# A decoder layer on eight cores: the second norm's transposes ahead of the qk groups, kC's transposes in a feed-forward tick

**Profile.** One profiled execution on the slowest core, in us unless ns is written; L12 is line 12 of the kernel. 1 busy time (PEld: TensorE's weight loads), 2 busy tenths in 40 slices (PEclk: granted clock), 3 DMA queues, 4 the chain that ended last, 5 costly groups with the idle time before them and its releaser, 6 DMA issues.

```text
span 4126.7 us, 64776 instructions; the slowest of 8 cores (4111.1 to 4126.7 us)
## 1 busy us (share of the span) xinstructions
PE 3692.3 (89%) x18765; PEld 1590.8 (39%) x19126; DVE 1991.7 (48%) x4132; ACT 1941.5 (47%) x3910; POOL 29.1 (1%) x48
## 2 busy tenths in 40 slices
PE   5675798998999998998989899998999999998988
PEld 2222343343344444333344444443344444443333
DVE  1322556464365546364365646455364646445342
ACT  1222444646544454646544454645544454645631
POOL 1000000000000000000000000000000000000000
PEclk7777899999999999999999999999999999999989
DMA  9599745452355545352354445253354535344243
GB/s 186 129 178 171 141 143 144 123 152 84 113 156 153 152 134 153 119 158 82 106 155 152 150 137 166 87 172 95 103 164 141 166 123 154 103 143 120 87 133 133
DMA packets 486894, 563.50 MB, mean 137 GB/s; under 512 B 29231, under 2 KB 448383, under 8 KB 486564
## 3 DMA queue, kind: packets, MB, share of 16 engines
q1 hardware_dynamic: 458052, 533.30, 43.1%
q0 software_dynamic: 28512, 26.04, 5.5%
HBM read 548.63 MB, written 61.90 MB: 148 GB/s over the span
## 4 chain that ended last, share of the span: by engine, by line
PE 70%; DVE 10%; DMA 6%; issue 6%; ACT 5%; SPq 1%; DVEq 0%; ACTq 0%
PE ps L792 27%; PE ps L828 19%; PE ps L953 7%; PE ps L932 4%; PE ps L799 4%; DMA s_wslot<-wb_in 2%; DMA s_arena<-w_ada 2%; PE ps L941 2%; DMA s_wslot<-wb_out 2%; PE ps L818 2%; DVE s_rp L1316 2%; PE ps L752 1%; ACT s_Pt L1141 1%; DVE s_x L1322 1%; DVE s_qBz L1363 1%
## 5 line engine op out<-in xcount | busy, mean ns | idle before, releaser
L792 PE MATMUL ps<-s_hT,s_wslot 128*128 128x512 bf16 x5487 | 1293.8, 384 | 78.9 <-DMA s_wslot<-wb_in 35.3
L1141 ACT ACTIVATE s_Pt<-ps,s_nbias 128x512 bf16<-128x512 f32 (+3 forms) x1280 | 728.0, 621 | 470.7 <-PE ps L932 239.6
L828 PE MATMUL ps<-s_wslot,s_arena 128*128 128x512 bf16 x3998 | 922.5, 379 | 5.2
L792 PEld LDWEIGHTS ps<-s_hT,s_wslot 128*128 128x128 bf16 x5632 | 542.6, 99 | 708.8 <-issue 114.5
L828 PEld LDWEIGHTS ps<-s_wslot,s_arena 128*128 128x128 bf16 x4096 | 397.9, 98 | 458.7 <-issue 0.2
L1425 DVE TENSOR_TENSOR s_arena<-s_arena 128x512 bf16<-128x512 bf16 x512 | 217.6, 425 | 734.4 <-ACT s_arena L1155 733.1
L1155 ACT ACTIVATE s_arena<-ps 128x512 bf16<-128x512 f32 x512 | 304.4, 595 | 443.4 <-PE ps L792 441.2
L799 PE MATMUL ps<-s_wslot,s_hT 128*128 128x512 bf16 x1502 | 351.4, 390 | 30.4 <-DMA s_wslot<-wb_in 28.6
L953 PE MATMUL ps<-s_Pt,s_Vint 128*128 128x512 bf16 (+3 forms) x1224 | 335.1, 351 | 22.1 <-issue 9.4
L1403 DVE TENSOR_TENSOR s_Pt<-s_Pt,s_Mown 128x256 bf16<-128x256 bf16 (+1 forms) x512 | 127.9, 256 | 344.6 <-ACT s_Pt L1141 331.3
L818 PE MATMUL ps<-s_wslot,s_attnT 128*128 128x512 bf16 x996 | 239.5, 392 | 60.9 <-DMA s_wslot<-wb_out 48.8
(11 more groups left out here) (161 smaller groups left out, 3066.8 us busy)
## 6 DMA issues: line engine op xcount, KB each, us to landing
s_wslot<-wb SPq DMA_DIRECT2D x256, 1024.0 KB, 6.4
s_wslot<-wb_in SPq DMA_DIRECT2D x96, 1024.0 KB, 6.7
s_R<-x SPq DMA_DIRECT2D x128, 512.0 KB, 9.2
s_wslot<-wb_out SPq DMA_DIRECT2D x32, 1024.0 KB, 10.1
out<-s_x SPq DMA_DIRECT2D x64, 512.0 KB, 11.9
s_arena<-w_ada SPq DMA_DIRECT2D x8, 2048.0 KB, 20.1
wb<-w_ff POOLq DMA_DIRECT2D x16, 1024.0 KB, 56.8
s_x<-w_ada SPq DMA_DIRECT2D x4, 2048.0 KB, 20.0
```

The costliest lines, as they stand in the source:

```text
L792: mm = e.matmul(ps[k][:, :], lhsT=wv(sl)[:, kc, c0:c0 + 128], rhs=hT[w][:, kc, :], start=(kc == 0), stop=(kc == 7))
L828: mm = e.matmul(ps[k][:, :], lhsT=uT[:, fc, tt * 128:(tt + 1) * 128], rhs=wv(sl)[:, fl, :], start=(fc == 0), stop=(fc == 31), skip_group_c ...
L1141: e.activation(out=Pt[:, (2 * st + par) % NPT, lo:TB], in_=ps[k][:, lo:TB], func=AF.Exp, bias=nbias[:, h:h + 1], scale=1.0).then_inc(free[ ...
```

**Old kernel.**

- time, median of 3 runs: 4124.22 us (4123.23 to 4127.82)
- time of the profiled execution: 4128.56 us
- its span on the slowest core: 4126.7 us (cores: 4111.1 to 4126.7)
- granted TensorE clock, mean: 0.952
- TensorE busy (PE): 3692.3 us, 89%
- VectorE busy (DVE): 1991.7 us, 48%
- ScalarE busy (ACT): 1941.5 us, 47%
- chain that ended last: PE 70%, DVE 10%, DMA 6%, issue 6%, ACT 5%

**Reference program.**

```python
# x (32, 2048, 1024) float32; one layer; every norm is followed by a shift and a scale from c
h = modulate(rmsnorm(x, g_mix), shift_a, scale_a)
gq, gk, gv, gr, gg, mq, mk, mv = split(h @ w_in)        # 4 GLA heads, 8 MoBA heads
log_a = log_sigmoid(gg @ w_gla_gate + b_gla_gate) / 16
# GLA, chunked: b is the running sum of log_a in a chunk
att = tril((q * exp(b - b_ref)) @ (k * exp(b_ref - b)).T)
o = att @ v + (q * exp(b)) @ state
state = decay * state + (k * exp(b_last - b)).T @ v
o_gla = rmsnorm(o) * silu(gr)
# MoBA: softmax attention over the own block of 256 keys and the top 3 earlier ones
o_moba = moba_mixer(mq, mk, mv, rel_bias)
x = x + gate_a * (concat(o_gla, o_moba) @ w_out)
h = modulate(rmsnorm(x, g_mlp), shift_m, scale_m)
x = x + gate_m * (square(relu(h @ w_ff1)) @ w_ff2)      # 4096 wide
out = rmsnorm(x, g_final)
```

**Modification.** The second norm's transposes are put ahead of the four `qk` groups in the list; before, they stood behind them. `kct` leaves the front and is put into the second tick (t = 1), with banks of the ring `G` in place of `A`. All of GLA's steps come two ticks later. The order of each engine's work follows from the list; no item is added or removed.

```diff
     for _k, _t in GLA_STEPS:
-        GLA_AT.setdefault(7 * _c + _t, []).append((_c, _k))
+        GLA_AT.setdefault(7 * _c + _t + 2, []).append((_c, _k))
...
                 if i == 2:
                     self.take(("bb", n), "A")
                     add(("bb", n))
+            if prev:
+                self.tp(f, 1, 0, None)
+                self.tp(f, 1, 1, None)
             s = self.wslot(("in", 0, 512))
             for i in range(4):
                 self.group("qk", n, i, s)
-            if prev:
-                self.tp(f, 1, 0, None)
-                self.tp(f, 1, 1, None)
-            for hb in range(2):
-                self.take(("kct", n, hb), "A")
-            add(("kct", n))
         else:
             for half in range(2):
                 self.tp(f, 1, half, None)
...
                 if i * MTICKS // nu == t:
                     units[i]()
+            if here and t == 1:
+                for hb in range(2):
+                    self.take(("kct", n, hb), "G")
+                add(("kct", n))
             if here:
                 for cc, k in GLA_AT.get(t, ()):
                     self.gla(n, k, 4 * n + cc)
```

**Estimate beforehand.** TensorE was taken to bound the kernel, standing still at the end of a block's front. Gains of 8 x 1.5 + 7 x 2.5, about 30 us, gave 4095 us, range 4070 to 4120.

**After the run.** The kernel needs nearly the same time, 0.38% less.

| | before | after |
|---|---|---|
| time, median of 7 runs | 4127.8 us | 4112.26 us |
| the profiled execution: time, span of the slowest core | 4128.56, 4126.7 us | 4112.26, 4110.5 us |
| granted TensorE clock, median core of each die | 0.953, 0.953 | 0.957, 0.957 |
| TensorE busy | 3692.3 us | 3684.3 us |

The ratio is 0.9962 (95% interval 0.9949 to 0.9974): the change makes the kernel faster by 0.38%, 15.7 us.

What follows compares the result with a forecast made beforehand.

Steps and rivals of the forecast that it cites:

- That the wait would only be exchanged: At the second norm's transposes: most of the 84.3 us wait stays, now for gr and gv banks, about 2.3 + 3.5 us a block.
- Blocks of much attention (T = 2 and 3): First feed-forward group starts 3.1 us earlier, 2.1 only moved work; 1.0 us gained, up to 1.0 more if warm; 8 x 1.5.
- the work moved behind it: Behind the first feed-forward group: kC's transposes, 1.06 us, and GLA's two first steps, an estimated 1.0, together 2.1 us.
- Blocks of less attention (T = 0 and 1): VectorE lags less at the last gv there, so each block gains an estimated 2 to 3 us; summed as 7 x 2.5.
- the forecast's path: After qk: the first P.V takes qk's banks 2 and 3, waits for VectorE until about 1885, then feed-forward starts near 1885.5.
- The low clock as the way to a slower kernel: New idle stretches leave four qk groups at low clock: about 4 us a block lost, 4150 us in all; slower 0.08.

**Why the direction was right and the size wrong.**

**The main cause.** The second norm's transposes wait as long as they did: 84.3 us for the banks of `qk` before, 85.4 us for the banks of `gr` and `gv` after. The last `gv` is read about 7.3 us after TensorE has made it (21.7 against 14.4 us from the first `gr` group on), for two reasons: ScalarE and VectorE start on `gr` some 8 us after TensorE, since they are at work on the second norm until then, and they pass each further group back and forth in 3.0 us or more. The gain of 15.7 us (ratio 0.9962) is what is left when one wait is exchanged for another: VectorE's `qk` products, 7.8 us a block, now overlap TensorE's `qk` groups and the first scores, and less of the work that follows runs at the low clock. On the slowest core of each profile TensorE is busy for 8.0 us less with the same work (3692.3 and 3684.3 us) and idle for 8.2 us less. With a second buffer for the sigmoid, which shortens that chain to 2.0 us a group and changes no arithmetic, the changed kernel took 4067.93 us, and the waits fell from 85.4 to 52.1 us.

**That the wait would only be exchanged** was right. Forecast were idle times of about 2.3 and 3.5 us a block in place of 5.6; measured were 2.53 and 3.88 in the block that was looked at.

**Blocks of much attention (T = 2 and 3): right in sum, in part by luck.** Forecast 8 x 1.5 = 12 us; measured 4 x 0.50 + 4 x 2.35 = 11.4, so neither kind gained the 1.5 us. In the block of T = 3 that the forecast was worked out on, the first feed-forward group starts 1.6 us earlier, not 3.1: counted from the first `gr` group it was at 36.97 us and is at 35.39. The four `qk` groups behind the new gap take 8.4 us instead of 7.1, partly at the low clock, and VectorE ends them 1.2 us later than forecast. In return that feed-forward group took 1.05 us less, as the forecast allowed for, and the work moved behind it costs 1.3 us at full clock (0.61 us for kC's transposes, some 0.7 for GLA's two first steps), not 2.1.

**Blocks of less attention (T = 0 and 1): the step that failed.** The prediction had VectorE less late at the last `gv` there and estimated 2 to 3 us for each, 7 x 2.5 = 17.5 us. By the medians it is as late in every kind of block (21.6 to 22.1 us after the first `gr` group began). Three blocks of T = 1 gained 1.2 us each, and the three of T = 0 gained nothing. What stands in the way there is the place of the banks, which the ring gives out differently to each kind: the forecast's path, on which the first P.V takes the last two banks of `qk`, is that of T = 2 and 3. With T = 0 the first scores come right behind `qk`, take two of its banks, and in every such block wait 0.30 and 0.94 us for VectorE's second and third `qk` group. With T = 1 the first feed-forward group waits 1.4 us for the third; there the gain comes with a wait that went with kC's transposes, 1.49 us of the scores for a bank that they had held. That a different order of the banks would free these waits was not tried.

The estimate had been read from one block of T = 0, which was an exception. There TensorE had waited 3.40 us for weights ahead of `gr`, and ScalarE came to `gr` 3.8 us after TensorE (2127.08 against 2123.26) instead of some 8, so that the last `gv` was read at 17.7 us. Of the 24 blocks of T = 0 on all cores six were read before 21 us. These are its rows, and the wait of another block of T = 0, all of the kernel before:

```profile
2113.41 10.02 PE L818 MATMUL ps<-s_wslot,s_attnT 128*128 128x512 bf16 x32 [3.40 <-DMA s_wslot<-wb_out]
...
2123.26 10.52 PE L799 MATMUL ps<-s_wslot,s_hT 128*128 128x512 bf16 x47
...
2127.08 0.60 ACT L1064 ACTIVATE s_sig<-ps 128x512 f32<-128x512 f32 x1
...
2148.77 1.05 PE L779 MATMUL ps<-s_cb,s_arena 128*128 128x128 bf16 x16 [3.31 <-DVE s_arena L1368]
```

```profile
3091.68 1.87 PE L779 MATMUL ps<-s_cb,s_arena 128*128 128x128 bf16 x16 [6.48 <-DVE s_arena L1368]
```

17.5 - 3.6 = 13.9 us of the 30 forecast are missing through this term, and nearly all of the error. (The seventh block, the first of T = 1, could not be compared.)

**The low clock as the way to a slower kernel** was real and too large. The prediction feared that the new idle stretches would leave the four `qk` groups at the low clock, at 4 us a block. After the 3.88 us gap the second half of the transposes takes 1.86 us at a granted clock of 0.50, 1.2 GHz, and of the four `qk` groups only the first part runs at it. With TensorE kept busy through that gap by matmuls whose result is thrown away, the changed kernel took 4094.18 us (ratio 0.9924), so the low clock behind this gap costs 16 to 18 us, some 1.2 us a block. The Trainium skill, "TensorE: Matmul & The Clock Gate", section "What's actually happening", names two levels of the clock, 1.2 and 2.4 GHz; the trace agrees, with 0.50 and 1.00 in these stretches.

**Neither part does it alone.** With the transposes moved and kC's transposes left behind `qk`, the kernel took 4186.74 us (1.0143): it waits 82.0 us for `gr` and `gv`, and 50.8 us more at kC's transposes for the last `qk` product. With kC's transposes and GLA's steps moved alone it took 4139.24 us (1.0052, interval 0.9981 to 1.0123): the old wait stays, 88.9 us, and by the traces its blocks are 13 us longer in all. Moving kC's transposes is what hides VectorE's work on `qk`, and only once the second norm's transposes no longer wait for it. What the two ticks that GLA comes later do by themselves was not tried.

**To carry to other kernels.**

Before an item is moved away from a wait, find what will release it in its new place: here the banks in the ring were held by a chain between two other engines that was as late as the old one, and a second buffer in that chain (33 us on the kernel before, some 40 us on the changed one) was worth more than the move. Price the kinds of blocks one by one, from a block of each kind that is not itself an exception, and with the banks that each kind really gets; put two traces on a common mark before their times are compared. Moves that are each a loss can be a gain together, so a part that is tried alone says little of the whole.

**What the runs showed of the hardware.**

After a gap of 3.9 us on TensorE the same 16 transposes took 1.86 us instead of 1.05, at a granted clock of 0.50. With twelve matmuls of 512 columns in that gap, 2.75 us of work whose result is thrown away, the clock behind it was 1.00, and the kernel took 18 us less over 15 blocks.
